# Neighbourhood attention: another plan of projections, and the value products between the scores of two heads

**Profiler page.** One profiled execution on the slowest core, in us unless ns is written; L12 is line 12 of the kernel. 1 busy time (PEld: TensorE's weight loads), 2 busy tenths in 40 slices (PEclk: granted clock), 3 DMA queues, 4 the chain that ended last, 5 costly groups with the idle time before them and its releaser, 6 DMA issues.

```text
span 2243.5 us, 60924 instructions; the slowest of 8 cores (2231.2 to 2243.5 us)
## 1 busy us (share of the span) xinstructions
PE 1895.6 (84%) x19536; PEld 1334.5 (59%) x19536; DVE 1477.0 (66%) x3512; ACT 1498.2 (67%) x3380; POOL 1057.2 (47%) x1131
## 2 busy tenths in 40 slices
PE   6878888769898999988798788887797999899874
PEld 4556666645566666666455676666454666666631
DVE  2456666658577777776583566566584788778765
ACT  2556777738676777777486577777386778777743
POOL 1246666649522222222495466667594222222249
PEclk9999999989999999998898999999899999999988
DMA  9754654467899999999865536544668999999965
GB/s 298 178 129 97 139 107 126 86 138 210 211 174 195 211 204 199 169 156 152 188 210 149 134 85 149 106 115 91 143 216 204 183 179 181 173 184 169 178 173 188
DMA packets 657335, 368.88 MB, mean 164 GB/s; under 512 B 560576, under 2 KB 601856, under 8 KB 657024
## 3 DMA queue, kind: packets, MB, share of 16 engines
q1 hardware_dynamic: 609552, 322.74, 68.0%
q0 software_dynamic: 45888, 37.97, 12.7%
q10 hardware_dynamic: 1584, 4.29, 0.6%
HBM read 215.12 MB, written 36.70 MB: 112 GB/s over the span
## 4 chain that ended last, share of the span: by engine, by line
PE 29%; issue 17%; DVE 13%; DMA 12%; POOL 12%; SPq 9%; ACT 7%; DVEq 1%; ACTq 0%; POOLq 0%
PE psum L716 7%; POOL arena L1626 5%; SPq L1716 5%; PE psum L708 4%; PE psum L778 4%; PE psum L616 3%; PE psum L609 3%; DMA arena<-arena 3%; DVE t L1325 3%; DMA xt<-xt 2%; PE psum L629 2%; DMA arena<-xt 2%; PE psum L797 2%; DVE arena L1250 2%; DMA arena<-gla_dec_w 2%
## 5 line engine op out<-in xcount | busy, mean ns | idle before, releaser
L1045 ACT ACTIVATE arena<-t,nm 128x832 bf16<-128x832 f32 (+2 forms) x273 | 260.3, 954 | 88.6 <-DMA arena<-arena 43.5
L1320 DVE CUSTOM_DVE_ANT_0 t<-psum,arena 128x832 f32<-128x832 f32 (+1 forms) x272 | 263.6, 985 | 83.7 <-PE psum L778 62.2
L1590 POOL DMA_DIRECT2D arena<-na_w_in x192 | 104.9, 546 | 433.4 <-DVE nm L1320 265.5
L824 PE MATMUL psum<-arena,UT 128*128 128x512 bf16 x1120 | 261.1, 393 | 35.2 <-DVE xt L1364 17.2
L708 PE MATMUL psum<-hT,arena 128*128 128x512 bf16 (+1 forms) x1216 | 274.1, 372 | 9.2 <-ACT hT L1059 6.3
L716 PE MATMUL psum<-arena,hT 128*128 128x128 bf16 x4480 | 279.6, 222 | 1.3 <-ACT UT L1022 0.4
L616 PE MATMUL psum<-arena,hT 128*128 128x256 bf16 x2304 | 273.1, 275 | 5.4 <-DMA arena<-gla_wvg 4.0
L716 PEld LDWEIGHTS psum<-arena,hT 128*128 128x128 bf16 x4480 | 257.1, 99 | 23.7 <-issue 12.1
L616 PEld LDWEIGHTS psum<-arena,hT 128*128 128x128 bf16 x2304 | 223.7, 99 | 38.5 <-issue 7.2
L778 PE MATMUL psum<-arena,UT 64*128 64x256 bf16 (+4 forms) x1536 | 172.4, 282 | 64.1 <-DVE arena L1267 25.0
L824 PEld LDWEIGHTS psum<-arena,UT 128*128 128x128 bf16 x1120 | 111.6, 101 | 175.3 <-issue 59.5
(11 more groups left out here) (145 smaller groups left out, 4037.7 us busy)
## 6 DMA issues: line engine op xcount, KB each, us to landing
adaW<-ada_w SPq DMA_DIRECT2D x81, 512.0 KB, 4.7
xs<-arena SPq DMA_DIRECT2D x54, 512.0 KB, 3.7
xt<-xs SPq DMA_DIRECT2D x34, 512.0 KB, 4.7
lnb<-rope SPq DMA_DIRECT2D x32, 512.0 KB, 5.8
xt<-xt SPq DMA_DIRECT2D x128, 128.0 KB, 4.6
arena<-na_w_in POOLq DMA_DIRECT2D x192, 64.0 KB, 4.3
arena<-natab SPq DMA_DIRECT2D x64, 176.0 KB, 4.3
arena<-xs SPq DMA_DIRECT2D x18, 512.0 KB, 4.4
```

Of the source, the lines that this page charges most:

```text
L824: ins = e.matmul(ps[2 * (ti % 2) + nh][:, :], lhsT=UT[:, k, tk(t)], rhs=wout[k][:, nh * 512:(nh + 1) * 512], start=k == 0, stop=k == KC - 1)
L1045: e.activation(out=E_of(n + 1)[:, w:w + cols], in_=Sx_of(2 * n + 2 + hp)[:, 0:cols], func=AF.Exp, scale=-1.0, bias=nm[:, (n + 1) % T, hp:h ...
L1320: e.tensor_tensor_reduce(out=Sx_of(k)[:, c0:c0 + m], in0=S[hp][:, c0:c0 + m], in1=tab[:, 2 * (p % 2) + hp, tc:tc + m], scale=-1.0, scalar= ...
```

**Old kernel.**

| | before |
|---|---|
| time, median of 3 | 2247.75 us |
| the profiled execution: time, span | 2245.68 us, 2243.5 us |
| TensorE matmul busy | 1895.6 us (84%) |
| VectorE busy | 1477.0 us (66%) |
| ScalarE busy | 1498.2 us (67%) |
| chain that ended last: PE, issue, DVE, DMA, POOL | 29%, 17%, 13%, 12%, 12% |
| L778 (scores), PE: count, busy, idle before | 1536, 172.4 us, 64.1 us (25.0 of them to L1267) |

**Task.**

```python
NA_HEADS, NA_DH, NA_KH, NA_KW = 16, 64, 8, 16

def na_layer(h_lat, h_ctx, w_in, rpb, w_out, need_ctx):
    q, k, v, g = jnp.split(h_lat @ w_in, 4, axis=-1)
    q = to_heads(q, NA_HEADS) * NA_DH ** -0.5
    k = to_heads(k, NA_HEADS)
    v = to_heads(v, NA_HEADS)
    ...  # the same for the context: qc, kc, vc, gc
    y_lat = na_merge(na_latent(q, k, v, kc, vc, rpb), g, w_out)

def one_row(inp):            # in na_latent, for each of the 32 rows of the grid
    ...
    s_loc = jnp.einsum('bhqd,bhqkd->bhqk', q_r, k_g) + bias
    s_ctx = jnp.einsum('bhqd,bhcd->bhqc', q_r, kc)
    p = jax.nn.softmax(jnp.concatenate([s_loc, s_ctx], -1).astype(jnp.float32), axis=-1).astype(v.dtype)
    return (jnp.einsum('bhqk,bhqkd->bhqd', p[..., :kh * kw], v_g)
            + jnp.einsum('bhqc,bhcd->bhqd', p[..., kh * kw:], vc))

def na_merge(o, g, w_out):
    return (from_heads(o) * jax.nn.silu(g)) @ w_out
```

**Patch.** The plan of a head pair has the same units in other steps. In a step TensorE issues the scores of head 0 of tile n + 1, then the value products of tile n - 3, then the scores of head 1, then the plan's units, then the extra ones. The order on the other engines stays, but for the steps of the plan's units.

```diff
-        plan = ["q3", "v3", "g0", "q4", "k3", "K1", "g1", "v4", "k4", "K2", "g2", "Q1", "g3", "V1", "Q2", "V2"]
+        plan = ["q3", "k3", "g0", "v3", "K1", "k4", "q4", "g1", "v4", "K2", "g2", "g3", "Q1", "V1", "Q2", "V2"]
...
                     pe.wait_ge(v_k, l, p, key_block(t))
                     pe.wait_ge(a_prj, l, "q", p, query_block(t))
-                    for hp in range(2):
-                        if n >= 0:
-                            pe.wait_ge(v_m, l, n, hp)
-                        for j, (c0, key, m) in enumerate(na_tile(t)[0]):
-                            hs = slice(hp * 64, hp * 64 + 64)
-                            ins = e.matmul(S[hp][:, c0:c0 + m], lhsT=UT[hs, p, tk(t)], rhs=KT[p % 2][hs, key:key + m], start=True, stop=True)
-                            if j == len(na_tile(t)[0]) - 1:
-                                ins.then_inc(*p_s(l, n + 1, hp))
-                for unit in main.get(n, []):
-                    na_unit_free(l, before.get(unit))
-                    na_unit(l, unit, ps[bank[unit]])
+                    scores(l, n + 1, 0)
                 if 0 <= n - 3 < N:
                     ...  # the value products of tile n - 3, both heads
+                if n + 1 < N:
+                    scores(l, n + 1, 1)
+                for unit in main.get(n, []):
+                    na_unit_free(l, before.get(unit))
+                    na_unit(l, unit, ps[bank[unit]])
                 for unit in extra.get(n, []):
                     if unit[0] != "sc1":
                         na_unit_free(l, before.get(unit))
                         na_unit(l, unit, ps[bank[unit]])
+
+        def scores(l, n, hp):
+
+            T = len(na_tiles(l))
+            p, t = n // T, na_tiles(l)[n % T]
+            if n:
+                pe.wait_ge(v_m, l, n - 1, hp)
+            hs = slice(hp * 64, hp * 64 + 64)
+            for c0, key, m in na_tile(t)[0]:
+                ins = e.matmul(S[hp][:, c0:c0 + m], lhsT=UT[hs, p, tk(t)], rhs=KT[p % 2][hs, key:key + m], start=True, stop=True)
+            ins.then_inc(*p_s(l, n, hp))
```

**Forecast.** It took TensorE to set the pace in the neighbourhood layers and summed +46 us lost overlap, -8 us falling into existing waits and -27 us removed waits to about +11 us: 2258 us, range 2227 to 2285 us.

**Outcome.** Change in run time: +3.4%.

The changed kernel takes 2333.0 us (median of 5 runs) against 2247.75 us before; the ratio is 1.0339 (95% interval 1.0300 to 1.0379), so it is slower by 3.4%, about 76 us of 2248. The forecast was 2258 us with a range up to 2285 us: the side was right, the size far off.

What follows compares the result with a forecast made beforehand.

Steps and rivals of the forecast that it cites:

- What bounds the kernel: In the two neighbourhood layers TensorE sets the pace, busy for 89 to 91 us in stretches of 100 us.
- What the change removes: TensorE's waits for key copies and score buffers ahead of the scores, layers 1 and 3: 27 us gained in all.
- The parted heads: Scores of two heads lose their overlap in the array: 0.2 us for about 230 tiles, 46 us, minus about 8.
- The strongest way to the other side: Overlap worth less, waits for score buffers and key copies almost wholly gone: near 2225 us; chance of faster 0.31.

**Why the prediction was right in its side and wrong in its size.**

**What bounds the kernel.** It said that TensorE sets the pace in the neighbourhood layers. That held: in every variant VectorE waited for TensorE's scores (159 us before, 206 us after), and what TensorE was given to do lengthened the run.

**What the change removes: the term that failed.** It put the gain from earlier key copies and later use of the score buffers at 27 us, as if idle time that goes came back as time, and put nothing for what the value products would wait for at their new place. The waits did go (idle time ahead of the scores 64.1 us before, 20.9 us after), but the time did not come with them. With the new plan alone the wait for key copies fell from 25.0 to 1.0 us, further than foretold, and the kernel was 0.32% faster, 7 us (ratio 0.9968, 0.9945 to 0.9991). What the order on TensorE had to give went into the waits named below. A wait that goes on an engine with several partners is worth only what the next one leaves.

**The parted heads: the net nearly right, by luck.** The prediction said that the two heads overlap in the array when they run back to back, and that this is lost: 0.2 us a tile, 46 us in all, of which 8 us fall into idle time, so 38 us. The net came out at 36 us, but neither part did. The trace shows 0.34 us for the overlap (six matmuls take 0.47 us to the next work, 0.81 us with both heads put on the same rows; the prediction had counted 0.69 us for the columns alone) and, which it left out, about 0.1 us for every time TensorE goes from whole-array into 64-row matmuls (a projection of 32 matmuls takes 1.90 us ahead of scores, 1.80 us ahead of a unit with 128 rows) and 0.11 us in the tail of every group of them (832 columns at 2.4 GHz are 0.35 us; one head takes 0.46 us). The changed order has two groups a tile where there was one. By this the Trainium skill's "TensorEngine Tiling (Array Packing)", Key Properties, would have warned: it says that a change of tiling mode, unlike a change of tile, drains TensorE, and the trace agrees with about 0.2 us for a group more.

What the parted heads cost in time was shown by two kernels that differ in that order on TensorE and in the matching place of VectorE's emptying of the value bank, with the wait for that bank out of the way in both: with the heads together 0.96% above the kernel before (1.0060 to 1.0133), with the value products between them 2.55% (1.0180 to 1.0329), so 1.6%, 36 us. TensorE was busy for 88 us more (1911.9 and 1999.5 us), and 52 us of that fell into idle time. Of the two halves, lost overlap alone (both heads on the same rows in the kernel before) cost 1.0%, 23 us. That the changes of the row count carry the rest is what the start times say; the run made for it (the heads side by side, but in two groups a tile: 6.75% above before) moved other waits too, so their share in microseconds stays open.

**The value bank, missed.** The prediction did not look at what the value products wait for once they stand at the head of the step. All tiles of a group of four go into one PSUM bank, and VectorE empties it at the end of its step. Before the change the value products ended when the step's bias work was mostly done; at the head of the step they end before it, and the emptying comes behind two heads of bias work. TensorE waited 30.2 us for that in the changed kernel (6.4 us before), and 112.0 us when the heads were put together again, which is why that repair alone brought nothing (2334.99 us, ratio 1.0349). With VectorE emptying the bank between the bias work of the two heads, the changed kernel's wait fell to 5.3 us and its ratio from 1.0339 to 1.0255, about 19 us.

**The place itself, missed.** The value products of the same tile now come a projection earlier. With the heads together and the bank emptied early, 22 us of loss stay (0.96%), though the plan by itself gives 7 us. There the value products wait 42 us for the transposes' DMA, against 4.7 us before, and the idle time ahead of the scores is 36 us less. That the DMA wait makes the loss is argued from the trace; no run took it away.

**The sum and the main cause.** The main cause of the 76 us is the new place of the value products on TensorE, between the two heads and a projection earlier. Taken apart by the ratios: 36 us for the heads parted by them, 19 us for the value bank, 22 us for the place itself (transposes, net of what plan and score buffers give back). The traces give nearly the same parts without the linear attention layers: from the first to the last score matmul of its layer, both layers added up, median of the eight cores, the kernel before takes 904 us, the one with the heads together and the bank emptied early 920, the one with the value products between the heads and the bank emptied early 956, and the changed kernel 982, so 16, 36 and 25 us. The sum is built by taking one thing away after another, and the order matters: the heads put together without the bank bring nothing. The strongest way to the other side (overlap worth little, waits gone, 2225 us) failed too: the overlap was worth more, and the waits that went came back elsewhere. That the change was slower, as foretold, rests on the 38 us for the parted heads; the 27 us of gains set against them did not come, and in their place stood another 41 us of loss, with what the plan gives already taken off.

**What to carry to other kernels.**

Matmuls on different row groups of the array are one unit of work: keep them back to back, and count how often a step changes between 64 and 128 rows, for what is put between them costs its own time and a second entry and tail. When a unit of work moves earlier on its engine, list everything it waits for at the new place (its operand's DMA, the buffer it writes, who empties that and behind what), not only the waits that it leaves. And when a repair that the trace confirms brings no time, look for the wait that grew in its place, and take both away together.

**What the runs showed of the hardware that was not expected.**

Three score matmuls of one head and six of both heads, on rows 0 to 63 and 64 to 127, take nearly the same time to the next work: 0.45 to 0.46 us and 0.47 us. The second head is almost free, though the program issues all of them to one queue, head 0's three first. The same six on one row group take 0.81 us. The Trainium skill's "TensorE: Matmul & The Clock Gate", Part 3, says that small matmuls whose operands lie in distinct row groups run at the same time; the trace agrees, with a factor of about 1.7 here.

A group of 64-row matmuls between 128-row ones cost about 0.2 us beyond its columns, 0.1 us ahead of it and 0.11 us behind (832 columns of one head: 0.35 us at 2.4 GHz, 0.46 us from start to the next work). The 0.1 us also stood ahead of matmuls that use 128 rows and 32 columns of the array (a projection took 1.89 us up to them, 1.80 us up to one with 128 and 128).
